# Three seams of a three-model kernel: the order of slabs in the low-rank front, a norm split over two feed-forward projections, and operand work placed under an attention

**Profile.** The page is one execution under the profiler, slowest core; times in us unless marked ns, Lnnn a source line. Parts: engine busy times, 40 slices in busy tenths (PEclk is TensorE's granted clock), DMA queues, the critical chain, the costliest instruction groups (busy, mean ns, idle before and its releaser), DMA issues. The chain is left out here.

```text
span 3626.4 us, 50871 instructions
## 1 busy us (share of the span) xinstructions
PE 3333.6 (92%) x21218; PEld 2721.2 (75%) x21218; DVE 2040.0 (56%) x2756; ACT 940.6 (26%) x1662; POOL 462.1 (13%) x363
## 2 busy tenths in 40 slices
PE   7889999999899999899969889899989779899998
PEld 6678788878778877688748777687868568688786
DVE  6455644444464454699856663434446565688744
ACT  2036300111342241223253440222020460100104
POOL 0000111000013552100024430000020000100001
PEclk9899999999999999999989999999999889999998
DMA  3111122232304553332200003222222202322221
GB/s 131 50 54 48 47 93 93 79 108 90 87 28 159 186 174 112 103 110 94 73 28 4 3 4 116 70 93 93 93 71 93 96 1 82 104 93 93 73 96 70
DMA packets 210403, 298.62 MB, mean 82 GB/s; under 512 B 32802, under 2 KB 111278, under 8 KB 210062
## 3 DMA queue, kind: packets, MB, share of 16 engines
q1 hardware_dynamic: 210190, 295.59, 24.4%
HBM read 291.25 MB, written 4.32 MB: 82 GB/s over the span
## 5 line engine op out<-in xcount | busy, mean ns | idle before, releaser
L447 PE MATMUL bank<-h_hi_cut,ring_hi_cut 128*128 128x512 f32 x1960 | 774.9, 395 | 60.8 <-DVE h_cut L538 15.9
L447 PE MATMUL bank<-h_hi_cut,ring_cut 128*128 128x512 f32 x1960 | 768.2, 392 | 0.0
L447 PE MATMUL bank<-h_cut,ring_hi_cut 128*128 128x512 f32 x1864 | 731.5, 392 | 0.0
L500 DVE CAST ring_hi_cut<-ring 128x4096 fp32r<-128x4096 f32 (+3 forms) x97 | 197.7, 2038 | 641.0 <-DMA ring<-in_ffn_w_gu 138.6
L447 PEld LDWEIGHTS bank<-h_hi_cut,ring_hi_cut 128*128 128x128 f32 x1960 | 371.1, 189 | 145.9 <-issue 42.9
L447 PEld LDWEIGHTS bank<-h_hi_cut,ring_cut 128*128 128x128 f32 x1960 | 370.7, 189 | 79.9
L447 PEld LDWEIGHTS bank<-h_cut,ring_hi_cut 128*128 128x128 f32 x1864 | 353.0, 189 | 76.0 <-issue 2.2
L502 DVE TENSOR_TENSOR ring_cut<-ring,ring_hi_cut 128x4096 fp32r<-128x4096 f32 (+3 forms) x97 | 380.6, 3923 | 7.6 <-issue 0.4
L447 PE MATMUL bank<-hidden_cut,ring_hi_cut 128*128 128x512 f32 x848 | 324.9, 395 | 0.0
L447 PEld LDWEIGHTS bank<-hidden_cut,ring_hi_cut 128*128 128x128 f32 x848 | 159.9, 189 | 40.1 <-issue 1.2
L332 POOL TENSOR_TENSOR work<-work 128x512 f32<-128x512 f32 x35 | 52.7, 1507 | 1003.6 <-ACT work L316 1003.4
(11 more groups left out here) (606 smaller groups left out, 5909.1 us busy)
## 6 DMA issues: line engine op xcount, KB each, us to landing
ring<-in_ffn_w_gu SPq DMA_DIRECT2D x44, 1024.0 KB, 6.5
ring<-in_w_in SPq DMA_DIRECT2D x21, 2048.0 KB, 7.8
ada_w<-in_ada_w SPq DMA_DIRECT2D x12, 2048.0 KB, 8.0
ring<-in_w_up SPq DMA_DIRECT2D x22, 1024.0 KB, 6.8
ring<-in_w_ff_in SPq DMA_DIRECT2D x8, 2048.0 KB, 8.6
ring<-in_w_ff_out SPq DMA_DIRECT2D x8, 2048.0 KB, 8.0
ring<-in_ffn_w_down SPq DMA_DIRECT2D x8, 1536.0 KB, 6.6
ring<-in_w_out SPq DMA_DIRECT2D x6, 2048.0 KB, 7.9
```

Of the source, the lines that this page charges most:

```text
L447: last = nc.tensor.matmul(to, lhs, rhs, start=st and q == 0, stop=sp_ and q == len(parts) - 1)
L500: dve.tensor_copy(high, whole)
```

**Old kernel.**

| | before |
|---|---|
| median of three runs, us | 3627.01 (3626.55 to 3630.5) |
| the profiled execution: time, us | 3628.23 |
| the profiled execution: span, us | 3626.4 |
| PE busy, us (share of the span) | 3333.6 (92%) |
| PE weight loads busy, us | 2721.2 (75%) |
| DVE busy, us | 2040.0 (56%) |
| ACT busy, us | 940.6 (26%) |
| POOL busy, us | 462.1 (13%) |
| granted TensorE clock, mean | 0.96 |

**Task.**

```python
# first block, layer 0: a low-rank attention beside a dilated one
p = h @ ev_w_in                                   # 1024 -> q, k, v of 512; c_q 768, c_kv 256; k_pe 32
q = (_rmsnorm(c_q, q_gain) @ w_uq)                # 768 -> 8 heads x (64 + 32), rope on the 32
kv = (_rmsnorm(c_kv, kv_gain) @ w_ukv)            # 256 -> 8 heads x (64 + 64)
k_pe = _apply_rope(k_pe, cos, sin)
...
# second block, after the mixing
x = x + gt_m * (merged @ w_out[l])
h = _rms_norm(x, norm_ffn_gain[l]) * (1.0 + sc_f) + sh_f
x = x + gt_f * (jnp.square(jax.nn.relu(h @ w_ff_in[l])) @ w_ff_out[l])
return _rms_norm(x, final_gain)
...
# third block
hd = diff_attention(q1, q2, k1, k2, heads(dv, DA_HEADS), lam, rel_bias)
hd = head_rmsnorm(hd.transpose(0, 2, 1, 3), da_norm_g[l]) * (1.0 - lam_init)
yb = hd.reshape(Bsz, S, DA_WIDTH).astype(x.dtype) @ w_br_d[l]
g_a, g_b = jnp.split(gates, 2, axis=-1)           # gates = h @ w_in's last 2048 columns
mixed = jax.nn.sigmoid(g_a) * ya + jax.nn.sigmoid(g_b) * yb
```

**Change tried.** In the low-rank front the slabs get another order: v of the dilated attention comes fifth, then k_pe's columns, both slabs of w_ukv, and both of w_uq. The statistics of the low-rank parts are made one slab forward, and the rope of k_pe moves to slab 7.

`norm` is gone. `g_out2` gets a tail: ACT squares each tile of x as it is finished and writes x times the gain into h, POOL adds the squares, PE sums them over the channels, ACT takes the root. The feed-forward's input is then h = x gain + root shift, that is the former one times the root (`add_shift`); relu squared turns that factor into root squared, and the result is multiplied by the reciprocal of it after the second product (`square_factor`, `add_result`). The first slab of `g_ff_in` runs over k outside and four banks inside, tile by tile as the operands come.

In the third block the high and low parts of x times the gain (pairs 0 and 1) and of the gates' first slab, in eighths (pairs 2 and 3), are made inside the attention, by ACT and DVE; q's and the probabilities' tiles move to other buffers. The sum and root of the final norm move into `heads_to_channels`, and the block between is gone.

```diff
                     w_hi = ring_hi[:, slot, 0:nk * width].rearrange("p (k c) -> p k c", k=nk)
+                if shape and i is None and j == 0:
+                    for k in range(nk):
+                        pe.wait_ge(cut_acts.sem, cut_acts.done(k))
+                        for m in range(4):
+                            wc = slice(m * P, (m + 1) * P)
+                            for q, (p_w, p_a) in enumerate(((w_hi[:, k, wc], hi[k]), (w_hi[:, k, wc], lo[k]), (w[:, k, wc], hi[k]))):
+                                last = nc.tensor.matmul(bank[m][:], p_w, p_a, start=k == 0 and q == 0, stop=k == nk - 1 and q == 2)
+                            if k == nk - 1:
+                                last.then_inc(tile_done.sem, 1)
+                    return
...
                 for k in cut_here:
+                    if shape:
+                        act.wait_ge(shaped.sem, shaped.done(k))
...
                     k0, nk = kts(j)
+                    if shape and j == 0:
+                        for k in range(2):
+                            shape(dve, k).then_inc(shaped.sem, 1)
...
                             dve.tensor_tensor(lo[k], src[k], hi[k].bitcast(F32), ALU.subtract).then_inc(cut_acts.sem, 1)
+                            if shape and k + 2 < nk:
+                                shape(dve, k + 2).then_inc(shaped.sem, 1)
...
-        def norm(src, n, gain, dst, eps_col=0, shift=None, tail=None):
...
-        def attention(pairs, rows, q_of, k_of, scale, v_of, vdim, store, band=None, ops=None, causal=False, wide=None, at=h, beneath=None, each_pair=None, act_extra=None, dve_extra=None):
+        def attention(pairs, rows, q_of, k_of, scale, v_of, vdim, store, band=None, ops=None, causal=False, wide=None, at=None, beneath=None, each_pair=None, act_extra=None, dve_extra=None):
...
             with ExitStack() as ctx:
-                probs, probs_t, biased = at[:, 0:4, :], at[:, 4:6, :], at[:, 6:8, :]
+                probs, probs_t, biased = at or (h[:, 0:4, :], h[:, 4:6, :], h[:, 6:8, :])
...
-        g_ev_in = listed([ev_words(1536), ev_words(2048), ev_words(0), ev_words(512), ev_words(2560, 32), ev_words(1024), ukv_words(0), uq_words(0), ukv_words(1), uq_words(4)])
-        g_ev_in["kts"] = lambda j: (0, 8) if j < 6 else (14, 2) if j in (6, 8) else (8, 6)
+        g_ev_in = listed([ev_words(1536), ev_words(2048), ev_words(0), ev_words(512), ev_words(1024), ev_words(2560, 32), ukv_words(0), ukv_words(1), uq_words(0), uq_words(4)])
+        g_ev_in["kts"] = lambda j: (0, 8) if j < 6 else (14, 2) if j in (6, 7) else (8, 6)
...
                 def _(pe):
+                    if pe_first:
+                        pe_first(pe)
...
                 def swapped_columns(dve, j, words):
-                    if j == 4:
+                    if j == 5:
...
                         dve.drain()
-                    if j in (7, 9):
+                    if j in (8, 9):
...
                         return dve.tensor_tensor(c_qkv[:, j * 4 + m, :], ps[:], r_row, ALU.mult)
-                    if j == 4:
+                    if j == 5:
...
                         return dve.tensor_tensor(k_b[0:64, 2 * m + 1, :], ps[64:128, :], rkv[64:128, :], ALU.mult)
-                    head = (j - 7) * 2 + m
+                    head = (j - 8) * 4 + m
...
                 def keep_v(act, j, m, ps, n, s):
-                    if j == 8 and m == 0:
+                    if j == 7 and m == 0:
...
                         rows_gone(act)
-                    to, col = (v_a, r_col) if j == 5 else (v_b, rkv_col)
+                    to, col = (v_a, r_col) if j == 4 else (v_b, rkv_col)
...
                             act.activation(ssq[:, k // 6, :] if k in (0, 6) else work[:, k % 2, :], c_qkv[:, k, :], ACT.Square).then_inc(mq["sq"].sem, 1)
-                    if j == 4:
+                    if j == 3:
...
                         act.activation(rkv_col[:], bank[3][:, 0:ST], ACT.Sqrt, bias=eps[:, 0:1], scale=1.0 / 256).then_inc(mq["root"].sem, 1)
-                    if j == 5:
+                    if j == 7:
...
                             dve.scalar_tensor_tensor(c_qkv_cut[:, k, :], c_qkv[:, k, :], c_gain(k), c_hi[:, k, :].bitcast(F32), ALU.mult, ALU.subtract).then_inc(mq["lo"].sem, 1)
-                    if j == 5:
-                        until(dve, "table", 0)
+                    if j == 7:
...
                         dve.tensor_tensor(kr[64:96, 1, :], kr[64:96, 1, :], kr[64:96, 0, :], ALU.add).then_inc(mq["kpe"].sem, 1)
+                    if j == 4:
+                        until(dve, "table", 0)
...
                 project(g_ev_in, hcut + [c_qkv_cut[:, k, :] for k in range(DT)], hhi + [c_hi[:, k, :] for k in range(DT)], rms=True, kts=g_ev_in["kts"],
-                        vector=take_ev, vector_tiles=lambda j: () if j in (5, 8) else (0, 1, 2, 3), scalar=keep_v,
-                        scalar_tiles=lambda j: (0, 1, 2, 3) if j in (5, 8) else (), tiles=lambda j: [64] if j == 4 else [P] * 4,
-                        mode=lambda j: "tok" if j in (5, 8) else "ch", cols=lambda j: 64 if j == 4 else 512, sp_body=table_here, pe_body=c_on_pe,
+                        vector=take_ev, vector_tiles=lambda j: () if j in (4, 7) else (0, 1, 2, 3), scalar=keep_v,
+                        scalar_tiles=lambda j: (0, 1, 2, 3) if j in (4, 7) else (), tiles=lambda j: [64] if j == 5 else [P] * 4,
+                        mode=lambda j: "tok" if j in (4, 7) else "ch", cols=lambda j: 64 if j == 5 else 512, sp_body=table_here, pe_body=c_on_pe,
...
                     return dve.scalar_tensor_tensor(x[:, n, :], ps[:], mod[:, 16 + n:17 + n], x[:, n, :], ALU.mult, ALU.add)
+
+                def squares_on_act(act):
+                    for k in range(DT):
+                        act.wait_ge(dve_took.sem, dve_took.done(k))
+                        if k >= 3:
+                            act.wait_ge(tail_sum.sem, tail_sum.done(k - 3))
+                        act.activation(work[:, k % 2, :] if k else sqsum, x[:, k, :], ACT.Square).then_inc(tail_sq.sem, 1)
+                        act.activation(h[:, k, :], x[:, k, :], ACT.Copy, scale=gain_f[:, k:k + 1])
+                        if k == DT - 2:
+                            act.activation(r_col[:, 0:1], eps[:, 0:1], ACT.Sqrt)
+                    act.wait_ge(summed.sem, summed.done(0))
+                    act.activation(r_row, bank[0][:], ACT.Sqrt, bias=eps[:, 0:1], scale=1.0 / D)
+
+                def squares_on_pool(pool):
+                    pool.wait_ge(tail_sq.sem, tail_sq.done(0))
+                    for k in range(1, DT - 1):
+                        pool.wait_ge(tail_sq.sem, tail_sq.done(k))
+                        pool.tensor_tensor(sqsum, sqsum, work[:, k % 2, :], ALU.add)
+                        pool.drain().then_inc(tail_sum.sem, 1)
+
+                def squares_on_pe(pe):
+                    pe.wait_ge(dve_took.sem, dve_took.done(0))
+                    pe.wait_ge(tail_sum.sem, tail_sum.done(DT - 3))
+                    nc.tensor.matmul(bank[0][:], ones, sqsum, start=True, stop=False)
+                    pe.wait_ge(tail_sq.sem, tail_sq.done(DT - 1))
+                    nc.tensor.matmul(bank[0][:], ones, work[:, (DT - 1) % 2, :], start=False, stop=True).then_inc(summed.sem, 1)
...
                         src=[rkv[:, k, :] for k in range(DT)] + [z[:, k, :] for k in range(DT)], cut_here=range(2 * DT), kts=g_out2["kts"], group=2,
-                        vector=add_modulated, sp_body=x_back)
+                        vector=add_modulated, sp_body=x_back, act_tail=squares_on_act, pool_tail=squares_on_pool, pe_tail=squares_on_pe)
                 mx["back"].advance(DT)
-            norm(x, DT, lambda k: gain_f[:, k:k + 1], h, shift=lambda k: mod[:, 24 + k:25 + k])
+                tail_sq.advance(DT)
+                tail_sum.advance(DT - 2)
+                summed.advance(1)
             s_one = sb(late, "s_one", [P, S])
+            r_square = h[:, DT - 1, :]
...
                     return act.activation(hidden[:, n, :], work[:, m, :], ACT.Square)
-                project(g_ff_in, hcut, hhi, src=htiles, cut_here=range(DT), scalar=relu_sq, looped=True,
+
+                def add_shift(dve, k):
+                    last = dve.scalar_tensor_tensor(h[:, k, :], r_row, mod[:, 24 + k:25 + k], h[:, k, :], ALU.mult, ALU.add)
+                    if k == DT - 1:
+                        dve.tensor_copy(s_one[:], r_row)
+                    return last
+
+                def square_factor(dve):
+                    dve.reciprocal(r_square, s_one[:])
+                    dve.drain()
+                    dve.tensor_tensor(r_square, r_square, r_square, ALU.mult)
+                    dve.drain()
+
+                def add_result(dve, j, m, ps, n, s):
+                    dve.scalar_tensor_tensor(ps[:], ps[:], mod[:, 40 + n:41 + n], r_square, ALU.mult, ALU.mult)
+                    dve.drain()
+                    return dve.tensor_tensor(x[:, n, :], ps[:], x[:, n, :], ALU.add)
```

(95 more changed lines are left out.)

**Forecast.** The prediction took PE to bound the kernel at 92% of the span and summed its idle stretches at three seams: 18 (front) + 17 (norm) + 5 (gates) = 40 us saved, giving 3587 us, range 3577 to 3602 us.

**After the run.** Change in run time: -1.0%.

| | before | after |
|---|---|---|
| median of four runs each, us | 3626.78 (3626.07 to 3630.5) | 3590.27 (3586.92 to 3592.9) |
| the profiled execution: span, us | 3626.4 | 3591.0 |
| PE busy, us | 3333.6 | 3331.0 |
| DVE busy, us | 2040.0 | 2043.5 |
| ACT busy, us | 940.6 | 946.8 |

The ratio is 0.9898, 95% interval 0.9882 to 0.9914: 36.5 us faster. The two profiled spans are 35.4 us apart. No engine has less to do; PE stands idle for less time. The four runs of the kernel after took 3586.92 and 3587.74 us at a mean granted clock of 0.966 and 0.967, and 3592.9 and 3592.81 us at 0.962 and 0.963; the profiled execution is the last of these.

A forecast was written before the change was run, and what follows sets the result against it.

The forecast's parts named there:

- Front, forecast 18: Low-rank front: 14 to 15 us of PE waits go and fewer restarts add some 3, together 18 us saved.
- one of 7 to 8 us: Low-rank front: of PE's three waits for cut slabs only that before the first w_uq slab stays, 7 to 8 us.
- fewer restarts at half clock: Low-rank front: PE restarts at half clock two times fewer, adding some 3 us to the saving.
- Norm, forecast 17 net: Between projection and feed-forward: about 7 us of path remain, 17 to 18 saved, extra multiply costs 1; 17 in the sum.
- the extra multiply: At the feed-forward's end: one more multiply was to cost 1 us.
- Gates, forecast 5 net: Before the gates: 12 us of block and cut go, the attention's pairs lengthen; net 5 us saved.
- the gap at 12 us: In front of the gates: the block and the cut where PE waited 10.84 us go, 12 us.
- the stretch of a pair: Third block's attention: 2.8 us more ACT work per pair was to lengthen each pair by 1.5 to 2 us.
- The sum, 40 against 36.5: Whole kernel: front 18, norm 17 and gates 5 were to save 40 us.

**Why the prediction came out as it did.**

I forecast 3587 us (3577 to 3602); the kernel took 3590.27, 36.5 us less than before instead of 40.

- **The main cause.** PE, 92% busy, stood idle at three seams, and the change fills them. Between the same instructions of the two traces 20.7 us are gone in the low-rank front, 18.8 between the projection and the second feed-forward, and 13.1 between the third block's attention and its gates, less 10.2 us by which that attention got longer. With one part alone put into the kernel before, the front gave 18.1 us, the norm 15.7 and the gates 5.8.

- **Front, forecast 18: right to 3 us in its own stretch, for the most part for the reasons given.** I had said that of three waits (22.2 us) only one of 7 to 8 us would stay, in front of the first w_uq slab, because its load begins late and DVE first takes the w_ukv tiles and makes the rope. It is 7.62 us, and the waits add up to 8.5. But the tiles and the rope hold the cut back by only some 1.2 us behind the load; 5.9 us are the cut itself. I gave 3 us for fewer restarts at half clock, and PE's busy time in the stretch fell by 6.9, as the granted clock rose from 0.87 to 0.96. How far that term was too small is not settled: another execution of the old front, with the same waits and a clock of 0.89, was busy for 3.7 us less than the one compared here. I also didn't name that the statistics had to move with the slabs. With the new order alone and the statistics left at slab 5, the two reciprocals of 3.3 us stand in front of a cut that PE needs; the stretch is 8.2 us longer, and the kernel with the front alone took 3614.8 us that way instead of 3608.9.

- **Norm, forecast 17 net: measured 16.8 in the trace and 15.7 alone.** I had left 7 us for a square, a sum, a root, a block's end and the first tile; it is 5.9. The reciprocal of 3.35 us left the path because relu squared lets the factor be divided out at the end. The Trainium skill, in "VectorE: DVE Perf Modes", section "Walkthrough: the 8-slice pipeline in each mode", says that the reciprocal is an iterative divide with a repeat count of 8. This trace agrees in direction: 3.3 us on 128 x 512, against 0.69 us for a multiply of the same tile, 4.8 times. At the feed-forward 2.0 us came back, not the 1 us that I gave for the extra multiply: 0.8 up to its second product and 1.2 behind.

- **Gates, forecast 5 net: the mechanism was half right, and where the number came near it was partly luck.** From before the gates' part to behind it the trace gives 2.3 us; alone in the kernel before, the part gave 5.8. I put the gap at 12 us; it shrank by 13.1, and the gates' first slab starts at full clock (0.47 us a matmul and not 0.79). I put the stretch of a pair at 1.5 to 2 us, from ACT's load; the pairs went from 12.9 to 15.9 us. The step that failed is that I costed the added work by ACT's busy share alone and put DVE's half at nothing, without a look at where it stands in the queue. DVE's added operation, which also waits for ACT's half, stood in front of the step that empties PE's output bank. With it moved behind that step the pairs take 14.8 us; with it taken out of the attention altogether, 14.8 as well. The 1.9 us that are left are the size that I gave to ACT. In the kernel without DVE's half in the attention ACT's rows show no wait from its second operation of a pair to the last, and each added activation holds the next copy back by 0.61 us. That ACT makes these 1.9 us is argued from these rows; no kernel without its activations was run.

- **The sum, 40 against 36.5.** In their own stretches the parts come to 20.7 + 16.8 + 2.3 = 39.8 us, with 0.9 ahead of the front and 1.4 behind the gates. That this is so near to 40 is luck: the front gave 2.7 us more than I said and the gates 2.7 less. The term that I did not have is the unchanged code between the front and the norm, which took 6.7 us longer in the profiled execution. The traces show the first of it at the seam behind the low-rank attention, where the clock was 0.77 in one execution and 1.00 in another with the same instructions. Whether this loss comes with the new start times or with the single execution stays open. The kernel with the front alone shows it as well (20.7 us ahead, then 14.1), but each of these two executions is among the longer ones of its kernel (3592.81 us, where others took 3586.92 and 3587.74; 3612.31, the longest of four). The kernel with DVE's half of the gates' operands behind the attention has the same front, and its lead did not shrink: 19.5 us behind the front and 21.6 at 1.8 ms.

**What to carry to other kernels.**

Where PE eats slabs that another engine has to prepare, order them so that a long slab covers the load and the cut of what follows, put short ones beside each other, and move the statistics that feed them forward in the same step, or the reciprocals take the place of the waits that were removed. A norm's factor need not be on the path: scale by the root instead of dividing when the next function lets the factor through (relu squared does), and divide where there is time. Work laid under another stage is priced by what stands behind it in the engine's queue, and not by the engine's busy share alone: put it behind the step that frees a buffer for the engine that bounds the stage (DVE's sixteen operations cost 4.8 us more in front of that step than behind it).

**What the runs showed of the hardware.**

The same instructions, with the same waits before them, ran at either level of the clock. Timeline of PE behind the low-rank attention, sixteen transposes after a wait of 1.08 us; first the kernel after, then the kernel with DVE's low parts behind the third block's attention, which has the same code here:

```profile
282.82 3.07 PE L728 MATMUL bank<-squares,c_hi 128*128 128x128 f32 x16 [1.08 <-PEq L817]
```

```profile
282.14 1.94 PE L728 MATMUL bank<-squares,c_hi 128*128 128x128 f32 x16 [1.08 <-PEq L817]
```

And the windows around them, in the same order:

```profile
278.00:288.00 10.00, 7.88 (x53) 6.99 (x52) 4.67 (x13) 2.52 (x6) 1.04 (x2) 0.77 0.01 2
```

```profile
277.00:287.00 10.00, 7.39 (x57) 6.52 (x57) 4.99 (x15) 2.83 (x6) 1.36 (x3) 1.00 0.01 2
```

In the one the granted clock fell to the lower of its two levels (1.2 GHz) after an attention of full clock and a wait of 1.08 us, in the other it stayed at the upper (2.4 GHz). Such seams add up: by 1.8 ms the two executions are 8.3 us apart on the same instructions (1814.62 and 1806.29 us at the same reciprocal), of which 0.8 were there before the front. The Trainium skill, in "TensorE: Matmul & The Clock Gate", Part 1, calls the clock's warm-up "run-variable", and counts different numbers of slow matmuls for one kernel; by that rule a lead of some us in one profiled execution need not be a gain of the edit, and these traces agree. The other way round as well, a part of 5.8 us can't be read off two executions: it takes several runs of each kernel, and a stretch is compared by its own length and not by the end of the span.
